# Loop projections in 512-column products: high weights stream the high and low parts of the tokens side by side, and VectorE adds the two halves

## The edit

In the loop, high weights x high tokens and high weights x low tokens become one product of 512 columns, since `xh` and `xl` now lie side by side for each row of 128; the sum of high x high and low x high stands in columns 0 to 255 of the bank, high x low in columns 256 to 511. ScalarE evicts the left half as before, and VectorE adds the right half to it (`joined`, four times a pair). The first of the four taps moves from VectorE to ScalarE. Of the root for the key lengths, VectorE keeps the two integer steps of the seed, and GpSimd does the three Newton steps; the product of `bv` with them moves from stage 6 to stage 10 of the chain. The code that writes `xh` and `xl` elsewhere changes in its views alone.

```diff
-        xh = place("xh", [P, KT, T], F32R)
-        xl = place("xl", [P, KT, T], F32R)
+        xs = place("xs", [P, KT, 2, T], F32R)
+        xh, xl = xs[:, :, 0, :], xs[:, :, 1, :]
...
@@ gpsimd @@
+            def key_length(p):
+
+                x, y, h = row[:, 1, :], row[:, 4, :], row[:, 13, :]
+                pool.wait_ge(sem("length"), nth("length", 1, p))
+                half, made = row[:, 14, :], 14 * p
+                pool.tensor_scalar(half, x, -0.5, None, ALU.mult).then_inc(sem("k_len"), 1)
+                for _ in range(3):
+                    for out_, a, b in ((h, y, y), (h, h, half)):
+                        pool.tensor_tensor(out_, a, b, ALU.mult).then_inc(sem("k_len"), 1)
+                        made += 1
+                        pool.wait_ge(sem("k_len"), made + 1)
+                    pool.tensor_scalar(h, h, 1.5, None, ALU.add).then_inc(sem("k_len"), 1)
+                    pool.wait_ge(sem("k_len"), made + 2)
+                    pool.tensor_tensor(y, y, h, ALU.mult).then_inc(sem("k_len"), 1)
+                    pool.wait_ge(sem("k_len"), made + 3)
+                    made += 2
+                pool.tensor_tensor(row[:, 5, :], y, x, ALU.mult).then_inc(sem("k_len"), 1)
             for p in range(PAIRS):
                 inverse_seed(p)
+                key_length(p)
@@ tensor, cols_quarter @@
-                        o = dense[:, bank + f, 0:T]
-                        pe.matmul(o, wh, mh[:, k, :], start=(k == 0), stop=False)
-                        pe.matmul(o, wh, ml[:, k, :], start=False, stop=False)
-                        mm = pe.matmul(o, wl, mh[:, k, :], start=False, stop=(k == KT - 1))
+                        pe.matmul(dense[:, bank + f, :], wh, xs[:, k].rearrange("p u n -> p (u n)"),
+                                  start=(k == 0), stop=False)
+                        mm = pe.matmul(dense[:, bank + f, 0:T], wl, xh[:, k, :], start=False, stop=(k == KT - 1))
@@ tensor, mixer_turn @@
                         if s == 0 and chain:
-                            pe.wait_ge(sem("pad2"), i)
+                            pe.wait_ge(sem("joined"), 4 * i - 1)
                         elif s == 1:
-                            pe.wait_ge(sem("z_in"), i) if chain else pe.wait_ge(sem("rows_out"), 5)
+                            pe.wait_ge(sem("joined"), 4 * i) if chain else pe.wait_ge(sem("rows_out"), 5)
                         elif s == 2:
-                            pe.wait_ge(sem("pad0"), i + 1)
+                            pe.wait_ge(sem("joined"), 4 * i + 1)
                         elif s == 3:
-                            pe.wait_ge(sem("pad1"), i + 1)
+                            pe.wait_ge(sem("joined"), 4 * i + 2)
@@ scalar @@
-                r.then_inc(sem(f"pad{s}"), 1)
+                r.then_inc(sem("evicted"), 1)
+
+            def first_tap(i, s):
+
+                act.wait_ge(sem("joined"), 4 * i + s + 1)
+                for f in range(2):
+                    act.activation((cq, ck, cv)[s][:, f, :], pad[:, f, 0:T], ACT.Copy,
+                                   scale=cw[:, 0, ds(16 * s + f + 2 * i, 1)]).then_inc(sem("first_tap"), 1)
...
-                    r.then_inc(sem("z_in"), 1)
+                    r.then_inc(sem("evicted"), 1)
...
-                    act.wait_ge(sem("z_in"), p + 1)
+                    act.wait_ge(sem("joined"), 4 * p + 4)
...
                     if k in (9, 17, 25):
                         pad_in(i, k // 8 - 1)
+                    elif k in (10, 18, 26):
+                        first_tap(i, k // 8 - 1)
@@ vector, conv @@
                 if n % 8 == 0:
-                    dve.wait_ge(sem(f"pad{s}"), i + 1)
+                    dve.wait_ge(sem("evicted"), 4 * i + s + 1)
+                    b0 = 2 * ((s + 1) % 2)
+                    dve.tensor_tensor(pad[:, :, 3:T + 3], pad[:, :, 3:T + 3], dense[:, b0:b0 + 2, T:2 * T],
+                                      ALU.add).then_inc(sem("joined"), 1)
+                    dve.wait_ge(sem("joined"), 4 * i + s + 1)
+                if j == 0:
+                    return
...
-                if j:
-                    dve.wait_ge(sem("taps"), 18 * i + 6 * s + 2 * (j - 1) + f + 1)
+                if j == 1:
+                    dve.wait_ge(sem("first_tap"), 6 * i + 2 * s + f + 1)
+                else:
+                    dve.wait_ge(sem("taps"), 12 * i + 4 * s + 2 * (j - 2) + f + 1)
                 name = f"conv{s}" if j == 3 else "taps"
-                if j == 0:
-                    dve.tensor_scalar(dst, src, tap, None, ALU.mult).then_inc(sem(name), 1)
-                else:
-                    dve.scalar_tensor_tensor(dst, src, tap, dst, ALU.mult, ALU.add).then_inc(sem(name), 1)
+                dve.scalar_tensor_tensor(dst, src, tap, dst, ALU.mult, ALU.add).then_inc(sem(name), 1)
@@ vector, root_seed: the two integer steps of inverse_root, which calls it @@
+            def root_seed(name, x, y, p):
...
@@ vector, chain_k @@
                 if k == 0:
 
+                    dve.wait_ge(sem("evicted"), 4 * p + 4)
+                    dve.tensor_tensor(zb[:], zb[:], dense[:, 0:2, T:2 * T], ALU.add).then_inc(sem("joined"), 1)
...
                 elif k == 4:
-                    inverse_root("length", row[:, 1, :], row[:, 4, :], p)
-                    dve.tensor_tensor(row[:, 5, :], row[:, 4, :], row[:, 1, :], ALU.mult).then_inc(sem("k_len"), 1)
+                    root_seed("length", row[:, 1, :], row[:, 4, :], p)
...
                 elif k == 6:
-                    dve.wait_ge(sem("k_len"), p + 1)
-                    dve.wait_ge(sem("v_copied"), p + 1)
-                    dve.tensor_tensor(bv[:], bv[:], each(row[:, 5, :], 4), ALU.mult).then_inc(sem("bv"), 1)
...
+                elif k == 10:
+                    dve.wait_ge(sem("k_len"), 14 * p + 14)
+                    dve.wait_ge(sem("v_copied"), p + 1)
+                    dve.tensor_tensor(bv[:], bv[:], each(row[:, 5, :], 4), ALU.mult).then_inc(sem("bv"), 1)
```

More of the change, by code:

```diff
@@ L112 @@
 SERIES = {"tanh": (0, 4), "y_out": (0, 7), "x_prod": (0, 6), "vu_out": (0, 5), "w_prod": (0, 2), "w_out": (0, 2),
-          "o_prod": (0, 2), "length": (0, 11), "rms": (0, 11)}
+          "o_prod": (0, 2), "length": (0, 2), "rms": (0, 11)}
 def nth(name, n, p):
@@ L350, in flat, with two @@
             return m.rearrange("p a b -> p (a b)")
+        def two(m):
+            return m.rearrange("p (k n) -> p k n", k=2)
         def flat2(m):
@@ L558, in _, with cols_quarter @@
         def _(pe):
-            def cols_quarter(pos, n, j, bank, mh, ml):
+            def cols_quarter(pos, n, j, bank):
                 pe.wait_ge(sem("lo_ready"), pos.val(n + 1))
@@ L884, in mixer_turn @@
                         if s == 0 and chain:
-                            pe.wait_ge(sem("pad2"), i)
+                            pe.wait_ge(sem("joined"), 4 * i - 1)
                         elif s == 1:
-                            pe.wait_ge(sem("z_in"), i) if chain else pe.wait_ge(sem("rows_out"), 5)
+                            pe.wait_ge(sem("joined"), 4 * i) if chain else pe.wait_ge(sem("rows_out"), 5)
                         elif s == 2:
-                            pe.wait_ge(sem("pad0"), i + 1)
+                            pe.wait_ge(sem("joined"), 4 * i + 1)
                         elif s == 3:
-                            pe.wait_ge(sem("pad1"), i + 1)
-                    cols_quarter(pos, k, k % 8, 2 * ((s + 1) % 2), xh, xl)
+                            pe.wait_ge(sem("joined"), 4 * i + 2)
+                    cols_quarter(pos, k, k % 8, 2 * ((s + 1) % 2))
                     if chain:
@@ L902, in _ @@
                 if n == 0:
-                    pe.wait_ge(sem("pad2"), PAIRS)
+                    pe.wait_ge(sem("joined"), 4 * PAIRS - 1)
                 elif n == 16:
-                    pe.wait_ge(sem("z_in"), PAIRS)
+                    pe.wait_ge(sem("joined"), 4 * PAIRS)
                 elif n % 16 == 0:
@@ L1056, in x_hi @@
                 act.wait_ge(sem("x_cols"), b + 1)
-                act.activation(flat(xh[:, 2 * b:2 * b + 2, :]), C[:, b % 4, :], ACT.Copy).then_inc(sem("x_hi"), 1)
+                act.activation(xh[:, 2 * b:2 * b + 2, :], two(C[:, b % 4, :]), ACT.Copy).then_inc(sem("x_hi"), 1)
             x_hi(0)
@@ L1274, in merged_hi @@
                 act.wait_ge(sem("m_cols"), b + 1)
-                act.activation(flat(xh[:, 2 * b:2 * b + 2, :]), C[:, b % 4, :], ACT.Copy,
+                act.activation(xh[:, 2 * b:2 * b + 2, :], two(C[:, b % 4, :]), ACT.Copy,
                                scale=0.5).then_inc(sem("m_hi"), 1)
@@ L1409, in x_lo @@
                 dve.wait_ge(sem("x_hi"), b + 1)
-                dve.tensor_tensor(flat(xl[:, 2 * b:2 * b + 2, :]), C[:, b % 4, :],
-                                  flat(xh[:, 2 * b:2 * b + 2, :]).bitcast(F32), ALU.subtract).then_inc(sem("x_lo"), 1)
+                dve.tensor_tensor(xl[:, 2 * b:2 * b + 2, :], two(C[:, b % 4, :]),
```

(19 more changed lines are left out.)

## The program it belongs to

```python
proj = h @ w_in + b_in                       # h: 256 x 2048
aq, ak, av, dq, dk_, dv_, dz, db, da, ga, gb = split_cols(proj, IN_SPLITS)
...
qkv = silu(causal_depthwise_conv(concat([dq, dk_, dv_]), dn_conv_w))   # 4 taps over time
q = l2_normalize(cq.reshape(B, S, 16, 128)) * (128 ** -0.5)
k = l2_normalize(ck.reshape(B, S, 16, 128))
...
o_dn = gated_delta_rule_chunked(q, k, v, g, beta)       # per head, triangular inverse and scan
o_dn = gated_rms_norm(o_dn, dz.reshape(B, S, 16, 128), dn_norm_g)
```

## Where the time went without the edit

| | before |
|---|---|
| time, median of 3 runs | 1934.03 us (1933.91 to 1936.76) |
| span of the profiled execution | 1932.6 us |
| TensorE matmul busy | 1912.7 us (99%), 10563 instructions |
| VectorE busy | 1269.1 us (66%), 2349 instructions |
| ScalarE busy | 1026.3 us (53%), 2068 instructions |
| GpSimd busy | 37.5 us (2%), 79 instructions |
| share of TensorE in the chain that ended last | 92% |
| granted TensorE clock | 9 or more tenths in all 40 slices |

### Profiler output for the unedited kernel

One profiled execution on the slowest core, in us unless ns is written; L12 is line 12 of the kernel. 1 busy time (PEld: TensorE's weight loads), 2 busy tenths in 40 slices (PEclk: granted clock), 3 DMA queues, 4 the chain that ended last, 5 costly groups with the idle time before them and its releaser, 6 DMA issues.

```text
span 1932.6 us, 29874 instructions
## 1 busy us (share of the span) xinstructions
PE 1912.7 (99%) x10563; PEld 1663.0 (86%) x10563; DVE 1269.1 (66%) x2349; ACT 1026.3 (53%) x2068; POOL 37.5 (2%) x79
## 2 busy tenths in 40 slices
PE   9999999999999999999999999999999999999997
PEld 7889999999999888888888788888888888888886
DVE  6657888888888766565665786555555555555555
ACT  4446666666666555455444554554444444544442
POOL 1000000000000000000000000000000000000000
PEclk9999999999999999999999999999999999999999
DMA  8665555455545557566566465565555555655552
GB/s 313 204 160 190 129 143 128 138 119 145 125 140 123 190 170 242 194 200 202 194 236 202 153 205 197 187 195 188 183 194 194 184 186 192 221 198 194 195 196 87
DMA packets 203893, 349.65 MB, mean 181 GB/s; under 512 B 6737, under 2 KB 72737, under 8 KB 202801
## 3 DMA queue, kind: packets, MB, share of 16 engines
q1 hardware_dynamic: 200560, 334.26, 52.5%
q0 software_dynamic: 3264, 14.47, 5.2%
HBM read 344.32 MB, written 2.10 MB: 179 GB/s over the span
## 4 chain that ended last, share of the span: by engine, by line
PE 92%; DVE 4%; ACT 1%; DMA 1%; issue 1%; DVEq 0%; SPq 0%; ACTq 0%
PE dense L581 23%; PE dense L582 23%; PE dense L583 23%; PE dense L569 5%; PE dense L570 5%; PE dense L571 5%; PE chain L735 2%; DMA raw<-in_w_in_dram 1%; DVE lo L1393 1%; PE chain L817 1%; ACT hi L1050 1%; ACT sE L1230 1%; PE chain L1002 0%; PE chain L744 0%; PE chain L835 0%
## 5 line engine op out<-in xcount | busy, mean ns | idle before, releaser
L1393 DVE TENSOR_TENSOR lo<-raw,hi 128x512 fp32r<-128x512 f32 x1256 | 851.4, 689 | 528.0 <-ACT hi L1050 525.4
L1050 ACT ACTIVATE hi<-raw 128x512 fp32r<-128x512 f32 x1256 | 777.0, 630 | 633.2 <-PE dense L583 600.6
L581 PE MATMUL dense<-hi,xh 128*128 128x512 f32 x1376 | 539.8, 392 | 3.9 <-DVE lo L1393 2.7
L583 PE MATMUL dense<-lo,xh 128*128 128x512 f32 x1376 | 535.9, 389 | 0.0
L582 PE MATMUL dense<-hi,xl 128*128 128x512 f32 x1376 | 535.5, 389 | 0.0
L581 PEld LDWEIGHTS dense<-hi,xh 128*128 128x128 f32 x1376 | 258.4, 188 | 57.6 <-issue 3.3
L583 PEld LDWEIGHTS dense<-lo,xh 128*128 128x128 f32 x1376 | 258.3, 188 | 54.5
L582 PEld LDWEIGHTS dense<-hi,xl 128*128 128x128 f32 x1376 | 258.5, 188 | 52.1
L569 PE MATMUL dense<-xh,hi 128*128 128x256 f32 x1024 | 303.3, 296 | 0.0
L571 PE MATMUL dense<-xh,lo 128*128 128x256 f32 x1024 | 289.4, 283 | 0.0
L570 PE MATMUL dense<-xl,hi 128*128 128x256 f32 x1024 | 289.2, 282 | 0.0
(11 more groups left out here) (310 smaller groups left out, 1510.0 us busy)
## 6 DMA issues: line engine op xcount, KB each, us to landing
raw<-in_w_in_dram SPq DMA_DIRECT2D x115, 1024.0 KB, 5.1
raw<-in_w_ffn_gate_dram SPq DMA_DIRECT2D x44, 1024.0 KB, 5.1
raw<-in_w_ffn_up_dram SPq DMA_DIRECT2D x44, 1024.0 KB, 5.0
raw<-in_w_ffn_down_dram SPq DMA_DIRECT2D x44, 1024.0 KB, 5.0
raw<-in_w_br_att_dram SPq DMA_DIRECT2D x16, 1024.0 KB, 5.0
raw<-in_w_br_dn_dram SPq DMA_DIRECT2D x16, 1024.0 KB, 5.0
raw<-in_w_out_dram SPq DMA_DIRECT2D x16, 1024.0 KB, 5.0
raw<-in_w_ple_gate_dram SPq DMA_DIRECT2D x16, 1024.0 KB, 5.1
```

Source lines behind the costliest of these rows:

```text
L581: pe.matmul(o, ah, hi[:, s, :], start=(k == 0), stop=False)
L583: mm = pe.matmul(o, ah, lo[:, s, :], start=False, stop=(k == nk - 1))
L1050: act.activation(hi[:, pos.slot(n), :], raw[:, slot, off:off + 512], ACT.Copy).then_inc(sem("hi_ready"), 1)
L1393: dve.tensor_tensor(lo[:, pos.slot(n), :], raw[:, slot, off:off + 512], hi[:, pos.slot(n), :].bitcast(F32), ALU.subtract).then_inc(sem("lo ...
```

## Timing with the edit

New time over old: 1.0064, so slower.

| | before | changed |
|---|---|---|
| time, median | 1935.39 us (4 runs, 1933.91 to 1937.21) | 1948.5 us (4 runs, 1944.12 to 1948.79) |
| ratio of the two | | 1.0064, 95% interval 1.0052 to 1.0077 |
| span of the profiled execution | 1932.6 us | 1947.0 us |
| TensorE busy, matmuls | 1912.7 us, 10563 | 1913.1 us, 9539 |

The change makes the kernel slower by 0.64%. The loop took 504.0 us before (130.9 to 634.9 us, read from the starts of its first and of the next stage's first product) and takes 518.7 us now (130.5 to 649.3 us); the rest of the kernel is as long as it was.

A forecast was written before the change was run, and what follows sets the result against it. The prediction took TensorE's own pace to bound the loop. From 1934.0 us it took 13.7 us for cheaper products and added 2 us of new waits, giving 1922 us, range 1918.5 to 1929 us.

The forecast's parts named there:

- TensorE sets the time in the loop: In the loop over eight head pairs, TensorE is busy 502.28 of 504 us, so only its pace can win time.
- the additions are off the path: In each pair VectorE gets additions, +2.8 us, loses taps, -2.1 us, and root steps, -1.6 us; none on the path.
- new waits are worth 2 us: Around the inverse's levels, where the key-length product falls beside a row maximum, VectorE is fullest: 2 us of new waits allowed.
- 512-column products are cheaper: In the loop, one 512 and one 256 take 0.3467 us against 0.36 us for three 256, 1024 times: 13.7 us saved.
- The way named to the other side: Hand-overs between ScalarE and VectorE make TensorE wait 0.6 us at each of 32 additions, 19 us: 1940 us; slower: 0.05.

## Review

### Why the prediction was wrong

**The main cause.** The forecast was 1922 us; the measured time is 1948.5 us against 1935.4 us. The slowdown comes from the additions on VectorE, those for v, z and k. With the 512-column products and no addition the kernel took 1929.25 us; with the four additions and nothing else of the change it took 1945.24 us. Leaving the additions for v and z out of that kernel gave 1935.29 us, leaving only the one for k out gave 1939.54 us. They lie on two chains of dependent work that TensorE waits for at the end. The triangular inverse of a pair of heads is built in levels, and for each VectorE prepares a matrix that TensorE then multiplies: the additions for v and z lie ahead of the first level, the one for k ahead of the last. Times of a "turn" below are those of one quarter of the projection and the small products behind it, 32 turns for each pair of heads, as means over seven pairs.

**That TensorE sets the time in the loop: right, but read as more than it says.** TensorE was busy for 502.28 of 504 us, and it was concluded that other engines had slack. A wait near zero tells only that nobody came late. In the kernel before, the first level matrix was ready at 390.35 us and TensorE's product with it began at 390.41 us, 0.06 us later. The changed kernel, where TensorE waited for this matrix, shows 0.05 to 0.06 us, so the slack had been 0.02 us at most. VectorE had been working without a gap of over 0.2 us for the 19 us up to 385.8 us, and what it made there led over ScalarE and GpSimd to this matrix.

**That the additions are off the path: this is the step that failed.** Their price was right (0.68 us busy, 0.69 us forecast). The sum was taken over a pair: +2.8 us of additions, -2.1 us of taps, -1.6 us of root, so VectorE's load would not rise, and it did not. But a sum over a pair does not tell where in the pair the work lies. The root is run behind the first level matrix, so moving it to GpSimd gives that path nothing: with the root back on VectorE the kernel took 1949.18 us, and the first level was late by 1.59 us a pair against 1.65 us. On the path to the first level came 0.80 us for v and 0.60 us for z, 1.40 us together. With products and additions alone, TensorE's turn there grew by 1.33 to 1.44 us in six of the seven pairs against the kernel with the products alone, 1.22 us in the mean of all seven. On the path to the last level came 0.83 us for k, and the turn there grew by 0.83 us. Of what was taken away, only first taps lay on these paths: the one of k brought the last level back to 0.44 us in the changed kernel, and the two of v, 0.52 us, were used up by the wait for their hand-over. The taps were also priced too low for ScalarE, at 0.36 us where one took 0.50 us.

**That new waits are worth 2 us: mis-sized.** TensorE's waits for VectorE rose from 0.6 us to 15.1 us in the loop (10.0, 4.2 and 0.9 us). The forecast had placed them at the product with the key lengths beside a row maximum; nothing waited there. It also left out that the clock would answer: behind three of the waits at the first level the granted clock went from 2.4 to 1.2 GHz for 3.4 us, and a pair of products took 0.64 us where it takes 0.35 us. The turn behind the wait is longer by 0.58 us in the mean over seven pairs, 4.1 us in all. The times of the changed kernel show it too: three runs took 1948.35 to 1948.79 us at a mean granted clock of 0.995 to 0.996, and the fourth 1944.12 us at 0.998. The Trainium skill, in "TensorE: Matmul & The Clock Gate", section "Terms", takes as the price of throttled time that time multiplied by the share of the clock that is missing; an estimate by it is 1.7 us for each of the three stretches. The trace has 1.4 us each by the turns, so it agrees roughly.

**That 512-column products are cheaper: right, but mis-sized.** The forecast took the pace of the dense stages, 0.2267 us, for the 512-column products, and with 0.12 us for the 256 it made 0.3467 us, 13.7 us saved. In the loop, where they alternate, a 512 and a 256 take 0.35 us in the median (0.2335 and 0.117 us), 0.01 us less than three of 256, and that is 10 us over 1024 of them. Taken by whole turns it is 0.033 us for an ordinary turn of four such pairs, 8.4 us over 256 turns. The kernel with the products alone is faster by only 5.0 us. Of the rest, 1.9 us are found as a new wait at the first level (0.27 us more than an ordinary turn, seven times), for there the path through VectorE sets the time and not TensorE's pace. Another 1.7 us stand in four other turns, 0.24 us for each pair; TensorE's waits for VectorE at the last level are 1.2 us of this. The Trainium skill, in "TensorE: Matmul & The Clock Gate", section "Back-to-back issue gap", gives for a single product at full clock its columns divided by 2.4 GHz and 2.5 ns more. By that formula an estimate of the saving is 2.5 ns for each 512-column product, 2.6 us in all; the trace differs, with 10 ns by the medians.

**The way named to the other side: near in size, wrong in place.** It was said that the hand-overs from engine to engine (ScalarE evicts, VectorE adds, ScalarE does the tap) could hold TensorE for 19 us. There is such an effect: ScalarE waits 2.55 us for the addition for v with a tanh and a split behind it, and VectorE then stands for 1.30 us. Yet with the first tap back on VectorE the kernel took 1947.69 us (1944.31 to 1948.34), not to be told from the changed one (1944.12 to 1948.79). The hand-over costs 0.60 us for each pair in the turns where q, k and v are first used, and it gives back 0.39 us at the last level, where the tap of k is off VectorE.

**What stays open.** What the addition for q costs by itself was not measured. The turns add up to the difference between the kernels with and without additions within 1 us, but the share of the clock in a time is not a fixed one: in five kernels with nearly the same wait at the first level (its turn 1.46 to 1.65 us longer than before) the profiled loops have three, three, three, one and no stretch at 1.2 GHz. What decides between them was not found. No kernel was tried that places the additions elsewhere.

### What to carry to other kernels

Before work is added to an engine that is not the bottleneck, follow the chain of dependent work from it to the next product of the bottleneck engine, and measure how long before that product its operand was ready. If it is no longer than it is where the engine does wait (0.05 to 0.06 us here), the chain has no slack. A sum of load over an iteration does not answer this: work taken away behind the point and work added ahead of it do not cancel. And where the bottleneck engine is made faster while such a chain stays as long as it was, part of the gain turns into a wait at once.

### What the runs showed of the hardware

A standstill of TensorE of 1.58 to 1.72 us was enough, in some pairs, for the granted clock to fall from 2.4 to 1.2 GHz for 3.4 us; in other pairs the same wait left it at 2.4 GHz. In the loops of the three kernels that have no such standstill (the kernel before, the one with the products alone, the one without the additions for v and z) it did not fall. Where it fell, a wait of 1.7 us cost some 1.4 us more in the turn behind it, nearly its own length again. 512-column fp32r products that alternate with 256-column ones, each with its own weights, go at 0.2335 and 0.117 us where a stream of 512-column ones goes at 0.2267 us and one of 256-column ones at 0.12 us. On GpSimd the steps on 128x4 took 0.20 to 0.61 us, as long as or longer than the 0.16 us of VectorE, and the fourteen of them 5.0 us from first start to last end (397.10 to 402.05 us).
